# Second stick-breaking key unit loaded into the indexer's relu tile, with its split and two top-k rounds moved

### What is the reference?

```python
n = modulate(rmsnorm(h, g_mix[l]), sh2, sc2)
proj = n @ w_in[l]
q_sb, k_sb, v_sb, q_d, k_d, v_d, q_i, k_i, w_i = jnp.split(proj, SPLIT_POINTS, axis=-1)
# mixer A: stick-breaking attention over q_sb, k_sb, v_sb (8 heads of 64)
z = einsum('bqhd,bshd->bhqs', q, k) * scale
log1m = where(strict, log_sigmoid(-z), 0.0)
after = cumsum(log1m, axis=3, reverse=True) - log1m
a = where(strict, exp(log_sigmoid(z) + after), 0.0)
# mixer B: the indexer's score picks 128 keys for each query
rel = relu(einsum('bqhd,bsd->bqhs', qi_blk, k_idx))
score = einsum('bqhs,bqh->bqs', rel, wi_blk) * idx_scale
score = where(causal, score, -inf)
top_val, sel = lax.top_k(score, 128)
logits = einsum('bqhd,bqkd->bhqk', q_blk, k_sel) * scale - slopes * dist
p = softmax(logits)
# then y_sb and y_d are projected, gated and merged; the second feed-forward follows
```

### What was edited?

Unit 13 (`V_K + 1`) no longer takes a slot of the ring but a new place, `S_RELU`, the 8 KB per partition of the relu products. Its load waits for `score_add` to reach 4 (the four relu products have been added up), and stands in SyncE's program behind unit `K1_BEHIND`, the last unit whose slot was held before by a unit below 12; by the tables this is unit 24, which waits for the second unit of `V_G1` (unit 11). Units 14 to 26 each take the slot that the unit before them in the order had, so each waits for a slot that comes free one place earlier; from unit 27 on the slots and waits are as before, but for the numbers of some ring slots. ScalarE makes the high halves of unit 13 behind `qd2`, VectorE its low halves behind 3 of the 16 top-k rounds (both stood before the indexer's products). VectorE does 3 rounds, these low halves, 10 rounds, softplus of the first half, 1 round, softplus of the second half, both low halves of softplus, and then the last 2 rounds; before it did 4, 10, softplus, 2, softplus, the mask `far`, and the low halves of softplus.

```diff
--- before.py
+++ after.py
@@ -63,20 +63,21 @@
 SPARE = 2
 FIRST_SLOTS = SPARE + RING + 1
 S_ACT = SPARE
-S_WLO0, S_WLO1, S_WHI0, S_WHI1, S_NLO, S_KSB, S_VSB, S_KEYS, S_PT, S_LOGIT, S_NHI = range(SPARE + RING, SPARE + RING + 11)
+S_WLO0, S_WLO1, S_WHI0, S_WHI1, S_NLO, S_KSB, S_VSB, S_KEYS, S_PT, S_LOGIT, S_NHI, S_RELU = range(SPARE + RING, SPARE + RING + 12)
 ADDED_SLOTS = {V_K: [S_WLO1], V_K + 1: [S_WHI0, S_KSB, S_NLO, S_NHI], V_V1: [S_WHI1, S_KEYS], V_GD + 1: [S_VSB, S_LOGIT],
                V_GD + 3: [S_PT]}
 HALF_FREED = {S_NLO: 2 * V_V1 + 1, S_NHI: 2 * V_V1 + 1}
 SCRATCH = 512
 FREED_WITH = {k: v for v, slots in ADDED_SLOTS.items() for k in slots}
-SLOTS = FIRST_SLOTS + len(FREED_WITH)
+SLOTS = FIRST_SLOTS + len(FREED_WITH) + 1
 ORDER = list(range(FIRST_SLOTS))
 SLOT_OF, BEFORE = [], []
 for v in range(V_END):
-    k = ORDER.pop(0)
+    k = S_RELU if v == V_K + 1 else ORDER.pop(0)
     BEFORE.append(max((u for u in range(v) if SLOT_OF[u] == k), default=None))
     SLOT_OF.append(k)
-    ORDER += [k] + ADDED_SLOTS.get(v, [])
+    ORDER += ([] if k == S_RELU else [k]) + ADDED_SLOTS.get(v, [])
+K1_BEHIND = max(v for v in range(V_END) if BEFORE[v] is not None and BEFORE[v] < V_K)
 
 
 SPLITS = list(range(2 * V_XA, 2 * V_XB + 2)) + list(range(2 * V_K, 2 * V_V1 + 2))
@@ -187,7 +188,7 @@
         place[0] += SPARE * 4 * SLOT
         ring_at = [spare_at + i * 4 * SLOT for i in range(SPARE)] + [mid_at + i * 4 * SLOT for i in range(RING)]
         ring_at += [raw_at + i * 4 * SLOT for i in (4, 5, 2, 3)] + [n_lo_at + 4 * SLOT]
-        ring_at += [raw_at, raw_at + 4 * SLOT, mid_at + RING * 4 * SLOT, mid_at + (RING + 1) * 4 * SLOT, n_hi_at, n_hi_at + 4 * SLOT]
+        ring_at += [raw_at, raw_at + 4 * SLOT, mid_at + RING * 4 * SLOT, mid_at + (RING + 1) * 4 * SLOT, n_hi_at, n_hi_at + 4 * SLOT, h_at]
         ring = [sb(f"ring{i}", [P, SLOT], at=at) for i, at in enumerate(ring_at)]
         ring_lo = [sb(f"ring_lo{i}", [P, SLOT], F32R, at=at) for i, at in enumerate(ring_at)]
         kd_hi, kd_lo, ki_hi, ki_lo = (sb(name, [P, S], F32R, at=mid_at + RING * 4 * SLOT + i * 2048)
@@ -353,6 +354,8 @@
                         sp_q.wait_ge(down_units, v - SPARE + 1)
                 elif v == SPARE + RING:
                     sp_q.wait_ge(down_tiles, 2 * KD)
+                elif slot == S_RELU:
+                    sp_q.wait_ge(score_add, NT)
                 elif BEFORE[v] is not None:
                     sp_q.wait_ge(w_used, 2 * BEFORE[v] + 2)
                 else:
@@ -430,7 +433,10 @@
                 if u >= 2 * UP_PAIRS + 3:
                     load(SPARE + u - 2 * UP_PAIRS - 3)
             for v in range(SPARE + UNITS1 - 2 * UP_PAIRS - 3, V_END):
-                load(v)
+                if v != V_K + 1:
+                    load(v)
+                if v == K1_BEHIND:
+                    load(V_K + 1)
             for c in range(2):
                 sp_q.wait_ge(h3, c + 1)
                 sp_q.dma_start(out[:, c * HALF:(c + 1) * HALF], h_out[:, c * HALF:(c + 1) * HALF]).then_inc(out_in, 16)
@@ -657,7 +663,6 @@
                     a.activation(qd_tok[:], ps[:, 0, 256:512], ACT.Copy).then_inc(q_std, 1)
                     a.activation(qsq[:], ps[:, 0, 256:512], ACT.Square).then_inc(q_std, 1)
                     values(0)
-                    his(V_K + 1)
                     act.wait_ge(q_norm, 1)
                     a.activation(qr[:, 0:NT], qr[:, 0:NT], ACT.Sqrt, bias=eps[:], scale=1.0 / HD).then_inc(q_std, 1)
             act.wait_ge(k_norm, 1)
@@ -681,6 +686,7 @@
             for n, (own, _) in enumerate(HALVES):
                 a.activation(qd2[own, :, n * OWN:(n + 1) * OWN], ps[own, 3, 0:NT * OWN].rearrange("p (t q) -> p t q", q=OWN),
                              ACT.Copy, scale=cols[own, C_GQ:C_GQ + 1]).then_inc(qd_hi_done, 1)
+            his(V_K + 1)
             his(V_V1)
             a.preload_act_table_set("natural_log_exp_and_others")
 
@@ -971,8 +977,6 @@
                                         HD ** -0.5 * NH ** -0.5, None, ALU.mult).then_inc(wi_done, 1)
                     dve.wait_ge(q_std, 2)
                     v.tensor_reduce(qr[:, 0:NT], qsq[:].rearrange("p (h n) -> p h n", n=HD), AX.X, ALU.add).then_inc(q_norm, 1)
-                    lo(2 * V_K + 2)
-                    lo(2 * V_K + 3)
                     dve.wait_ge(q_std, 3)
                     v.reciprocal(qr[:, 0:NT], qr[:, 0:NT]).then_inc(q_norm, 1)
             v.tensor_reduce(kr[:], ksq[:], AX.X, ALU.add).then_inc(k_norm, 1)
@@ -1021,8 +1025,10 @@
                 dve.wait_ge(w_used, 2 * v_end)
                 v.tensor_tensor(gates[y][:], ps[:, (0, 3)[y], :], gates[y][:], ALU.add).then_inc(gate_done, 1)
 
-            for n in range(4):
+            for n in range(3):
                 take(n)
+            lo(2 * V_K + 2)
+            lo(2 * V_K + 3)
             gate_bias_added(0, V_G1 + 2)
             for n, (own, other) in enumerate(HALVES):
                 dve.wait_ge(qd_hi_done, n + 1)
@@ -1032,7 +1038,7 @@
                                        op1=ALU.subtract).then_inc(qd_lo_done, 1)
             lo(2 * V_V1)
             lo(2 * V_V1 + 1)
-            for n in range(4, 14):
+            for n in range(3, 13):
                 take(n)
 
             def softplus(c):
@@ -1048,14 +1054,15 @@
                 v.tensor_tensor(sp_lo[:, two, :], sp[:, two, :], sp_hi[c][:].bitcast(F32), ALU.subtract).then_inc(sp_lo_done, 1)
 
             softplus(0)
+            take(13)
+            softplus(1)
+            softplus_lo(0)
+            softplus_lo(1)
             take(14)
             take(15)
-            softplus(1)
 
             dve.wait_ge(top, 1 + 2 * ROUNDS)
             v.tensor_scalar(far[:], score[:], THRESHOLD, BIG, ALU.is_gt, ALU.mult).then_inc(far_done, 1)
-            softplus_lo(0)
-            softplus_lo(1)
             dve.wait_ge(far_done, 1)
             v.tensor_tensor(far[:], far[:], penalty[:], ALU.add).then_inc(far_done, 1)
             dve.wait_ge(far_done, 2)
```

### What does the profiler show before the change?

One profiled execution on the slowest core, in us unless ns is written; L12 is line 12 of the kernel. 1 busy time (PEld: TensorE's weight loads), 2 busy tenths in 40 slices (PEclk: granted clock), 3 DMA queues, 4 the chain that ended last, 5 costly groups with the idle time before them and its releaser, 6 DMA issues.

```text
span 574.6 us, 8176 instructions; the slowest of 8 cores (571.9 to 574.6 us)
## 1 busy us (share of the span) xinstructions
PE 555.6 (97%) x2995; PEld 435.5 (76%) x2995; DVE 315.0 (55%) x484; ACT 171.7 (30%) x229; POOL 31.8 (6%) x43
## 2 busy tenths in 40 slices
PE   3699999999999999999999999999999999999997
PEld 3588888888888888888888888896968897653354
DVE  2799777677677677653121122279948876241111
ACT  5333532322332232232121121345533244420000
POOL 2000000000000000000000000337400000000000
PEclk8599999999999999999999999999999999999999
DMA  6999656977977977954655545108776699999995
GB/s 170 284 335 340 210 202 211 301 246 242 304 245 252 304 232 264 302 169 150 220 177 198 202 156 202 74 0 250 265 219 240 213 292 311 330 335 348 333 327 184
DMA packets 24518, 138.49 MB, mean 241 GB/s; under 512 B 2848, under 2 KB 3104, under 8 KB 12320
## 3 DMA queue, kind: packets, MB, share of 16 engines
q1 hardware_dynamic: 24480, 137.99, 73.7%
HBM read 137.71 MB, written 0.26 MB: 240 GB/s over the span
## 4 chain that ended last, share of the span: by engine, by line
PE 84%; DMA 9%; SPq 3%; DVE 2%; issue 1%; ACT 1%; POOL 0%; DVEq 0%; ACTq 0%; POOLq 0%
PE ps L1158 19%; PE ps L1157 19%; PE ps L1159 19%; PE ps L1341 8%; DMA ring<-stream 6%; SPq L373 3%; PE ps L1220 2%; PE ps L1224 2%; PE ps L1219 2%; PE ps L1305 2%; PE ps L1307 2%; PE ps L1306 2%; DMA first_raw<-first_up 2%; DMA h<-xT 1%; PE ps L1213 1%
## 5 line engine op out<-in xcount | busy, mean ns | idle before, releaser
L808 DVE TENSOR_TENSOR w_lo<-raw,w_hi 128x2048 fp32r<-128x2048 f32 x29 | 66.5, 2293 | 115.7 <-ACT w_hi L553 115.7
L1157 PE MATMUL ps<-n_hi,w_hi 128*128 128x512 f32 x312 | 121.4, 389 | 0.0
L1158 PE MATMUL ps<-n_lo,w_hi 128*128 128x512 f32 x312 | 121.4, 389 | 0.0
L1159 PE MATMUL ps<-n_hi,w_lo 128*128 128x512 f32 x296 | 115.1, 389 | 0.0
L553 ACT ACTIVATE w_hi<-raw 128x2048 fp32r<-128x2048 f32 x29 | 55.4, 1911 | 80.5 <-PE ps L1159 80.2
L1157 PE MATMUL ps<-mid,w_hi 128*128 128x512 f32 (+1 forms) x200 | 72.9, 364 | 0.0
L1158 PE MATMUL ps<-mid,w_hi 128*128 128x512 f32 (+1 forms) x200 | 72.7, 364 | 0.0
L1159 PE MATMUL ps<-mid,w_lo 128*128 128x512 f32 (+1 forms) x200 | 72.7, 364 | 0.0
L768 DVE SCALAR_TENSOR_TENSOR ada_ring<-ada_ring,sc 128x1024 f32<-128x1024 f32 x56 | 66.5, 1221 | 3.9 <-DMA ada_ring<-ada_rest 3.3
L1157 PEld LDWEIGHTS ps<-n_hi,w_hi 128*128 128x128 f32 x312 | 58.6, 188 | 12.2
L1158 PEld LDWEIGHTS ps<-n_lo,w_hi 128*128 128x128 f32 x312 | 58.6, 188 | 12.2
(11 more groups left out here) (265 smaller groups left out, 696.5 us busy)
## 6 DMA issues: line engine op xcount, KB each, us to landing
ring<-stream SPq DMA_DIRECT2D x58, 1024.0 KB, 13.6
ada_ring<-ada_rest SPq DMA_DIRECT2D x56, 512.0 KB, 8.6
raw<-up SPq DMA_DIRECT2D x18, 1024.0 KB, 7.8
raw<-down SPq DMA_DIRECT2D x11, 1024.0 KB, 6.0
slab<-ada_head SPq DMA_DIRECT2D x8, 1024.0 KB, 21.2
first_raw<-first_up SPq DMA_DIRECT2D x8, 512.0 KB, 21.9
h<-xT SPq DMA_DIRECT2D x4, 512.0 KB, 8.8
ring<-xv SPq DMA_DIRECT2D x2, 912.0 KB, 5.6
```

The source lines that it names most:

```text
L808: v.tensor_tensor(w_lo[u % 2][:], raw[u % 2][:], w_hi[u % 2][:].bitcast(F32), ALU.subtract).then_inc(lo_done, 1)
L1157: pe.matmul(dst, whi, xhi, start=first, stop=False, skip_group_check=True)
L1158: pe.matmul(dst, whi, xlo, start=False, stop=False, skip_group_check=True)
L1159: return pe.matmul(dst, wlo, xhi, start=False, stop=last, skip_group_check=True)
```

### How long did it take before?

| | before |
|---|---|
| time, median of 3 runs | 577.04 us |
| the profiled execution's own time | 576.17 us |
| its span, slowest core (core 6) | 574.6 us |
| spans of the 8 cores | 571.9 to 574.6 us |
| PE busy | 555.6 us, 97% |
| DVE busy | 315.0 us, 55% |
| ACT busy | 171.7 us, 30% |
| bytes by DMA | 138.49 MB, mean 241 GB/s |
| granted TensorE clock of core 6 | 0.985 |

### Faster or slower?

New time over old: 1.0114, so slower.

| | before | after |
|---|---|---|
| time, median of 4 runs | 576.81 us | 582.99 us |
| lowest and highest | 575.56, 577.19 us | 582.63, 583.57 us |
| the profiled execution's own time | 576.17 us | 583.23 us |
| its slowest core | core 6, 574.6 us | core 0, 581.7 us |
| spans of the 8 cores | 571.9 to 574.6 us | 576.8 to 581.7 us |

The ratio is 1.0114, with a 95% interval of 1.0102 to 1.0127: the change costs 6.2 us.

A forecast was written before the change was run, and what follows sets the result against it. The prediction took TensorE, running keys and values without a gap, and behind it the weight stream as bounds. No gain from the extra unit plus a 3.2 us stall gave 577.0 + 3.2 = 580.2 us, range 576.6 to 582.4 us.

The forecast's parts named there:

- TensorE loses 3.2 us: Ahead of the third key tile: unit 13 wanted at 443.17 us, tile starts about 446.4 us, so TensorE stalls 3.2 us.
- the end of the backlog: DMA queue ahead of unit 13: full to 437 us, then 0.63 busy for 6 us, so cleared near 440.8 us.
- The chain ends in transfers, so the end moves with the refill: Kernel's end: the chain closes with 34.31 us of transfers, so refill and end both move by the same 3.2 us.
- No gain from the unit in flight: Weight stream: one more unit in flight, units 14 to 26 loading one slot earlier, was expected to gain nothing.
- The reason given for it: At 467 to 469 us the queue runs dry; units brought forward only lengthen that gap and leave the tail unchanged.
- the tail stays as it is: End of the weight stream: unit 27 and later wait for the same points of TensorE's work, so the tail is unchanged.
- the other way that the prediction named: No stall at the keys, and one unit of 3.1 us leaves the tail: 574 us; faster by over 0.3% had chance 0.12.
- Give or take a microsecond: VectorE idles during the wait, but the last two rounds behind softplus keep it off TensorE's path, within about a microsecond.
- The rival, that the unit lands before 441 us because its packets share the queues with units 23 and 24: At the key tiles: unit 13 lands early enough that nothing stalls; no separate chance, faster by over 0.3% had 0.12.

### Why was the prediction wrong?

The direction was right, and so was the first half of the mechanism: unit 13 lands too late and TensorE waits for it. The step that failed is the term "TensorE loses 3.2 us". The time, 582.99 us, lies outside the range, which ended at 582.4 us, because the wait is longer than that on most cores and because the lower clock behind it was put at nothing without a reason.

**The main cause of the measured outcome.** The change issues the load of unit 13 at about 431 us, behind three or four units of 1 MB that have not landed yet; before, the unit had landed by about 402 us. So TensorE stands still ahead of the third key tile for 2.9 to 5.4 us by core, 4.3 us in the mean, and then loses 1.4 to 3.0 us more, 2.0 us in the mean (estimated as half of its busy time at granted clock 0.50), at half the clock. Together that is 6.3 us; the spans of the eight cores grew by 6.5 us in the mean. With the load issued two units sooner and everything else as changed, the kernel took 575.5 us, against 582.99 us as changed and 576.81 us before; with it one unit sooner, 579.09 us.

**The wait.** The prediction took the backlog of the DMA to end near 440.8 us, from a share of 0.63 over the six microseconds from 437 us, and added 3.1 us for the unit and 1.0 and 1.2 us for its first halves. These terms give 446.1 us and a wait of 2.9 us; the 446.4 and 3.2 us that it wrote are 0.3 us more than their sum. The weak term is the end of the backlog: on that core of the kernel before, core 6, the last unit ahead of the gap was issued at 431.11 us and landed 11.2 us later, at 442.3 us. A mean share of 0.63 hid that: it was 0.74 from 440 to 441 us and still 0.18 in the microsecond after.

```profile
431.11 0.33 SPq L373 DMA_DIRECT2D ring<-stream  x1
DMA to landing us min/median/max: 11.2/11.2/11.2
```

An estimate of the wait from such landings in the kernel before, with 3.1 us for the unit and the 2.4 us that the prediction's 446.4 us leaves for its halves (2.7 us on core 0 as measured), gives 3.4 to 5.3 us on the eight cores, 4.3 us in the mean; measured were 2.9 to 5.4 us, 4.3 us in the mean. It gives the size and the spread but not the core: the longest by this working is core 4, which waited 3.7 us, and the longest wait fell on core 0. Reading the DMA share on every core would not have helped. The 0.63 of the core that the prediction read is the largest of the eight, and core 0, which waited longest after the change, had 0.37 before, with the columns of the earlier trace rows:

```profile
437.00:443.00 6.00, 6.00 (x28) 4.95 (x28) 5.70 (x10) 0.60 (x2) 0.00 (x0) 1.00 0.37 98
```

In the profiled execution of the changed kernel core 0 moved about 4.6 MB between 431 us and the arrival of unit 13, core 6 3.8 MB; core 0 waited 5.4 us and was the slowest, 581.7 us. On core 6 the wait of 3.5 us and a span longer by 3.7 us look like the 3.2 us of the prediction, but that is partly luck: core 6 also lost 1.8 us at half clock, and made up for it by starting its key stage 0.7 us sooner than in the execution of before and by a wait of 0.5 us for the stream that fell away near the end. In another execution of the changed kernel core 6 was the slowest, at 581.1 us.

**The clock behind the wait was left out.** On core 0 the granted clock was 0.50 from about 447.2 to 454 us, the lower of the two levels, 1.2 GHz; TensorE had stood still from 442.7 to 448.1 us, and the fall came while it waited. Matmuls of 512 columns came every 0.43 us instead of 0.23 us. Twelve of them and a first one of 0.77 us cost about 12 x 0.20 + 0.54 = 2.9 us. On core 6 eight at 0.43 us and a first of 0.47 us cost about 1.8 us. The Trainium skill, "TensorE: Matmul & The Clock Gate", "Wait — 56ns, not 53.3ns?", gives 426.7 ns and 215.7 ns from start to start for 512 columns at the two levels; by that rule the trace agrees at 0.43 us, and at full clock it is slightly longer, 0.23 us. With 20 spare matmuls, 4.5 us of work, in the place of the wait the clock stayed at 1.00 and the kernel took 580.99 us, 2.0 us less with more work. Wait and clock together close core 0's account: its key stage began 1.0 us later in this execution than in that of before, it waited 5.4 us and lost 2.9 us at half clock, 9.3 us in all, and its span grew from 572.3 to 581.7 us, by 9.4 us.

**"The chain ends in transfers, so the end moves with the refill"** held on 3 of the 8 cores of the kernel before (1, 5 and 6), and even there TensorE waited only 0.4 to 0.5 us for these transfers. On the other five the chain from 420 us on is TensorE's own, with no transfer in it, but for VectorE's last steps. After the change the last 130 us are so on all eight: a microsecond that TensorE loses at the keys is not made up for later. The spans of the five cores grew by 6.1 to 9.4 us, those of the other three by 3.2 to 6.8 us.

**"No gain from the unit in flight"** was borne out in the time: with the wait gone and the extra unit still in flight the cores' spans are 571.9 to 573.8 us, against 571.9 to 574.6 us before. The reason given for it is shown in part. The queue does run drier ahead of the refill, on core 4 with a share of 0.47 from 463 to 465 us against 1.05 before. That the tail stays as it is was not borne out on the cores that can be compared: on core 4 the share from 564 to 566 us was 0.27 before and is 0.00 with the load two units sooner. Whether the unit in flight did that or one execution differs from another stays open; it changes nothing in the time, since TensorE hardly waited there. So the other way that the prediction named, a unit of 3.1 us out of the tail and 574 us, had no 3.1 us to take.

**"Give or take a microsecond" for VectorE's order** was borne out: its new order with the old loads took 574.7 to 575.0 us. Where unit 13 came late but its wait was short, TensorE stood up to 1.2 us for the logits later on.

**The rival, that the unit lands before 441 us because its packets share the queues with units 23 and 24**, fell: it landed at 441.7 to 445.5 us on the eight cores, on each 2.4 to 3.5 us behind unit 24. The Trainium skill, "DMA: Bandwidth & Descriptors", "Queues, rings and completion order", says that each DMA engine takes the descriptors of one issuing queue in ring order; by that rule the trace agrees: on core 0 units 23, 24 and 13, issued in this order, landed at 439.3, 442.0 and 445.5 us.

### What carries over to other kernels?

A load that is needed soon must be placed by what stands before it in the queue, not by when its slot is free: here each 1 MB transfer in front moved the time by 3.6 to 3.9 us, waits and clock together, and moving one issue by two places gave 7.5 us back (single executions, not timed beside the changed kernel). When such a wait is sized from a trace, take the landing of the last load ahead of it and not the DMA's mean share, do it on every core, and take the spread as the uncertainty of the slowest core, since which core is slowest changes from one execution to the next. Look also in the rows behind a wait for a lower clock. An extra buffer shortens the kernel only where TensorE waits for the stream; here that was 0.5 us at most before the change.

### What did the runs show of the hardware?

The granted clock falls some time after TensorE stops, so it can hit the work that follows a wait. On core 6 TensorE ran again from 445.9 us, the clock was whole to about 447 us and then at the lower level for 3 us (time, PE busy, granted clock, DMA share, GB/s):

```profile
446.00:447.00 1.00, 1.00 (x5) 1.00 0.98 410
447.00:448.00 1.00, 1.00 (x5) 0.58 1.01 426
448.00:449.00 1.00, 1.00 (x4) 0.50 1.02 418
449.00:450.00 1.00, 1.00 (x4) 0.50 0.15 49
450.00:451.00 1.00, 1.00 (x4) 0.71 0.07 16
451.00:452.00 1.00, 1.00 (x6) 1.00 0.00 0
```

All eight cores of the changed kernel show the lower level, behind waits of 2.9 to 5.4 us; on cores 0, 1 and 2 the fall came before TensorE ran again, on the others up to 1.4 us after. Two cores with waits of 1.1 and 1.8 us, with the load one unit sooner, do not show it. The clock stayed down for about 3 us on six cores and for nearly 7 us on cores 0 and 1.

The backlog of the DMA at the same point of the same program differs between the cores and between executions. From 431 to 443 us the kernel before moved 3.4 MB on core 6 and 2.6 MB on core 0; in the changed kernel it was core 0 that had some 0.8 MB more to move. Why was not tried and stays open.
